# Loading and splitting the first two weight blocks of a projection in another order

**Trace summary.** The page is one execution under the profiler, slowest core; times in us unless marked ns, Lnnn a source line. Parts: engine busy times, 40 slices in busy tenths (PEclk is TensorE's granted clock), DMA queues, the critical chain, the costliest instruction groups (busy, mean ns, idle before and its releaser), DMA issues. The chain is left out here.

```text
span 2612.8 us, 37654 instructions
## 1 busy us (share of the span) xinstructions
PE 2481.3 (95%) x13982; PEld 2142.4 (82%) x13982; DVE 1927.5 (74%) x3156; ACT 1394.0 (53%) x2501; POOL 730.9 (28%) x718
## 2 busy tenths in 40 slices
PE   8999979999999999999989977999999997999998
PEld 6887779999999888889966655878888777888887
DVE  4799888889888899969548876777776667544343
ACT  3677657767677672224335664555555556322222
POOL 1010324433334334436527773212111011000000
PEclk9999989999999999999999998999999999999999
DMA  7330063322323533377444644321110037622220
GB/s 266 107 102 4 1 217 97 94 88 91 94 82 107 193 95 102 95 262 247 144 128 146 196 168 141 87 61 50 45 45 25 21 112 238 202 85 85 97 97 25
DMA packets 227251, 296.59 MB, mean 114 GB/s; under 512 B 29044, under 2 KB 182396, under 8 KB 225277
## 3 DMA queue, kind: packets, MB, share of 16 engines
q1 hardware_dynamic: 204717, 222.31, 27.2%
q0 software_dynamic: 22352, 71.88, 7.8%
HBM read 183.93 MB, written 110.20 MB: 113 GB/s over the span
## 5 line engine op out<-in xcount | busy, mean ns | idle before, releaser
L871 PE MATMUL PS<-project_xh,project_wh 128*128 128x384 f32 (+1 forms) x1168 | 417.6, 358 | 2.4 <-ACT project_wh L884 2.4
L871 PE MATMUL PS<-project_xl,project_wh 128*128 128x384 f32 (+1 forms) x1168 | 417.2, 357 | 0.0
L871 PE MATMUL PS<-project_xh,project_wl 128*128 128x384 f32 (+1 forms) x1168 | 417.1, 357 | 0.0
L983 DVE TENSOR_SCALAR_CACHE_REDUCE spare_spare<-all_S,project_cand 128x768 bf16<-128x768 f32 (+8 forms) x288 | 291.9, 1038 | 0.0
L2311 ACT CAST attend_pth<-PS 128x512 fp32r<-128x512 f32 x272 | 156.0, 582 | 222.3 <-PE PS L2124 221.4
L2446 DVE TENSOR_TENSOR attend_ptl<-PS,attend_pth 128x512 fp32r<-128x512 f32 x272 | 185.4, 688 | 109.5 <-ACT attend_pth L2311 108.7
L871 PEld LDWEIGHTS PS<-project_xh,project_wh 128*128 128x128 f32 x1168 | 219.6, 188 | 21.2 <-ACT project_wh L884 2.6
L871 PEld LDWEIGHTS PS<-project_xh,project_wl 128*128 128x128 f32 x1168 | 219.7, 188 | 18.9
L871 PEld LDWEIGHTS PS<-project_xl,project_wh 128*128 128x128 f32 x1168 | 219.6, 188 | 19.0
L941 POOL TENSOR_TENSOR project_wl<-project_raw,project_wh 128x1024 fp32r<-128x1024 f32 x80 | 209.2, 2636 | 32.6 <-ACT project_wh L884 32.4
L2218 PE MATMUL PS<-out_high_wh,out_mh 128*128 128x512 f32 x544 | 213.4, 392 | 0.0
(11 more groups left out here) (351 smaller groups left out, 6035.8 us busy)
## 6 DMA issues: line engine op xcount, KB each, us to landing
project_raw<-in_w_in SPq DMA_DIRECT2D x80, 512.0 KB, 4.0
featT<-project_st POOLq DMA_DIRECT2D x90, 192.0 KB, 2.5
all_S<-featT SPq DMA_DIRECT2D x12, 1024.0 KB, 5.7
x_parts<-index_s_x POOLq DMA_DIRECT2D x10, 1024.0 KB, 7.1
ssd_x<-x_tok SPq DMA_DIRECT2D x17, 512.0 KB, 5.0
ssd_gate_and_g<-gate_s SPq DMA_DIRECT2D x17, 512.0 KB, 6.2
y_ssd<-ssd_gate_and_g SPq DMA_DIRECT2D x17, 512.0 KB, 3.1
out_mix<-y_ssd SPq DMA_DIRECT2D x17, 512.0 KB, 3.8
```

Of the source, the lines that this page charges most:

```text
L871: last = nc.tensor.matmul(PS[:, r % 8, 0:w], lhsT, rhs, start=(k == 0 and j == 0), stop=(k == KT - 1 and j == 2))
L983: v.tensor_scalar(spare[:, o:o + L], tile_scores(j), bound(j), None, op, ALU.add, accum_out=into[:, j:j + 1]).then_inc(counted, 1)
```

**Starting point.**

| | us |
|---|---|
| time before, median of 3 (lowest, highest) | 2607.44 (2605.79, 2614.89) |
| the profiled execution's own time | 2614.77 |
| its span | 2612.8 |
| PE busy | 2481.3 (95%) |
| DVE busy | 1927.5 (74%) |
| ACT busy | 1394.0 (53%) |
| POOL busy | 730.9 (28%) |

**Task.**

```python
h = jnp.einsum('bld,de->ble', x, w_in)          # d = 1024, e = 5720
z_s, xbc, dtr, q, k, v, z_a, qi, ki, wi = jnp.split(h, cuts, axis=-1)
dt = jax.nn.softplus(dt_raw + dt_bias);  a_neg = -jnp.exp(a_log)
# later: indexer scores, the top-k keys of each query (k = 256 for prompts), attention over those,
# SSD scan, output projection, layer norm
```

**Change tried.** The loads are issued in another order and without waits between them: half blocks of block 0, pieces of x (two, two and four contraction tiles), and block 1, whose raw halves go into `st`, the staging buffer of results. The loads of `dt_bias` and `a_log` come behind these. VectorE makes the four low parts of blocks 0 and 1, counted on the semaphore `w_first`; GpSimd's counter `w_lo` begins with block 2. On ScalarE the four casts stand ahead of the softplus, on VectorE the four subtractions do. TensorE's first four results are made in five steps, each with waits of its own.

```diff
@@ -643,8 +643,9 @@
         count, want, above, room = (m(n, [P, NSEL]) for n in ("count", "want", "above", "room"))
 
         raw_in = [sem("raw_in0"), sem("raw_in1")]
-        w_hi, w_lo = sem("w_hi"), sem("w_lo")
-        x_in, x_first = [sem(f"x_in{i}") for i in range(3)], sem("x_first")
+        w_hi, w_lo, w_first = sem("w_hi"), sem("w_lo"), sem("w_first")
+        second_in = [sem("second_in0"), sem("second_in1")]
+        x_in, x_first = [sem(f"x_in{i}") for i in range(3)], [sem("x_first0"), sem("x_first1")]
         proj, proj_out = sem("proj"), sem("proj_out")
         st_out = [nc.alloc_semaphore(name=f"st_out{i}") for i in range(8)]
         step, counted, sel = sem("step"), sem("counted"), sem("sel")
@@ -739,6 +740,10 @@
 
             return len([r for r in range(upto) if slot(r) == i])
 
+        def second(kh):
+
+            return st[:, 2 * kh:2 * kh + 2, :].rearrange("p a c -> p (a c)").rearrange("p (k c) -> p k c", c=2 * P)
+
         def staged(r):
 
             i, n = slot(r), outs[r][5] // P
@@ -780,32 +785,36 @@
                     for t in tiles:
                         sp.wait_ge(sel, 2 + 5 * (SEL.index(t) + 1))
                         sp.dma_start(b.masks[:, SOFF[t]:SOFF[t] + keys_of(t)], mask_at(t)).then_inc(signal, 16)
-                for dst, src in ((dtb, "dt_bias"), (aneg, "a_log")):
-                    sp.dma_start(dst[:, :], b.ins[src].partition_broadcast(P)).then_inc(dt_in, 16)
-
                 def load_weights(blk, kh):
                     c = cols[blk % len(cols)]
                     sp.dma_start(raw[:, kh], b.w_rows[:, 4 * kh:4 * kh + 4, c:c + 2 * P]).then_inc(raw_in[kh], 16)
 
-                def load_first_x(kh):
-                    kk, w = slice(4 * kh, 4 * kh + 4), even_pieces(HW)[0][1]
+                def load_first_x(k0, k1, landed):
+                    kk, w = slice(k0, k1), even_pieces(HW)[0][1]
                     for i in range(2):
-                        sp.dma_start(xp[i][:, kk, 0:w].bitcast(F32), b.x_parts[i, :, kk, 0:w]
-                                     ).then_inc((x_first, x_in[0])[kh], 16)
+                        sp.dma_start(xp[i][:, kk, 0:w].bitcast(F32), b.x_parts[i, :, kk, 0:w]).then_inc(landed, 16)
+
+                def load_second(kh):
+                    sp.dma_start(second(kh), b.w_rows[:, 4 * kh:4 * kh + 4, cols[1]:cols[1] + 2 * P]
+                                 ).then_inc(second_in[kh], 16)
                 load_weights(0, 0)
+                load_first_x(0, 2, x_first[0])
+                load_second(0)
+                load_first_x(2, 4, x_first[1])
                 load_weights(0, 1)
-                load_first_x(0)
-                sp.wait_ge(w_lo, 1)
-                load_weights(1, 0)
-                load_first_x(1)
-                sp.wait_ge(w_lo, 2)
-                load_weights(1, 1)
+                load_first_x(4, 8, x_in[0])
+                load_second(1)
+                for dst, src in ((dtb, "dt_bias"), (aneg, "a_log")):
+                    sp.dma_start(dst[:, :], b.ins[src].partition_broadcast(P)).then_inc(dt_in, 16)
                 load_x(0, (1, 2))
                 for blk in range(2, NBLK):
                     if blk == NBLK // 2 + 2:
                         load_x(1, (0, 1))
                     for kh in range(2):
-                        sp.wait_ge(w_lo, 2 * blk + kh - 1)
+                        if blk == 2:
+                            sp.wait_ge(w_first, 1 + 2 * kh)
+                        else:
+                            sp.wait_ge(w_lo, 2 * (blk - 3) + kh + 1)
                         load_weights(blk, kh)
                     if blk == CONV_FROM:
                         store_masks(LOWS, mask_st[0])
@@ -824,30 +833,28 @@
             @block.tensor
             def _(pe):
                 w = outs[0][5]
-                for kh in range(2):
-                    pe.wait_ge((x_first, x_in[0])[kh], 32)
-                    for f in range(4):
-                        if f % 2 == 0:
-                            pe.wait_ge(w_hi, f + kh + 1)
-                            pe.wait_ge(w_lo, f + kh + 1)
-                        for k in range(4 * kh, 4 * kh + 4):
+                for landed, half, fs, ks in ((x_first[0], 1, (0, 1), (0, 1)), (x_first[1], 1, (0, 1), (2, 3)),
+                                             (x_first[1], 2, (2, 3), (0, 1, 2, 3)), (x_in[0], 3, (0, 1), (4, 5, 6, 7)),
+                                             (x_in[0], 4, (2, 3), (4, 5, 6, 7))):
+                    pe.wait_ge(landed, 32)
+                    pe.wait_ge(w_first, half)
+                    for f in fs:
+                        for k in ks:
                             for j, (a, x) in enumerate(PARTS):
                                 last = nc.tensor.matmul(PS[:, f, 0:w], wp[a][:, f // 2, k, (f % 2) * P:(f % 2 + 1) * P],
                                                         xp[x][:, k, 0:w], start=(k == 0 and j == 0),
                                                         stop=(k == KT - 1 and j == 2))
-                        if kh:
+                        if ks[-1] == KT - 1:
                             last.then_inc(proj, 1)
                 r = 4
                 for blk in range(NBLK):
                     hf = blk // len(cols)
-                    pe.wait_ge(w_hi, 2 * blk + 2)
-                    pe.wait_ge(w_lo, 2 * blk + 2)
+                    wait(pe, w_lo, 2 * (blk - 2) + 2)
                     while r < used[blk]:
                         _, n, kind, i, c0, w = outs[r]
                         own = hf * len(cols) + n
                         if own > blk and c0 == 0 and i == 2:
-                            pe.wait_ge(w_hi, 2 * own + 2)
-                            pe.wait_ge(w_lo, 2 * own + 2)
+                            wait(pe, w_lo, 2 * (own - 2) + 2)
                         wait(pe, proj_out, r - 7)
                         if kind == "x":
                             pe.wait_ge(silu_done, i + 1)
@@ -880,7 +887,7 @@
                         if blk >= 2:
                             act.wait_ge(proj, used[blk - 2])
                         for kh in range(2):
-                            act.wait_ge(raw_in[kh], 16 * (blk + 1))
+                            act.wait_ge(raw_in[kh], 16 * blk)
                             nc.scalar.copy(wp[0][:, blk % 2, 4 * kh:4 * kh + 4, :], raw[:, kh]).then_inc(w_hi, 1)
 
                 def silu(f):
@@ -890,6 +897,11 @@
                     dst = acc[f % 3] if f < XF else b.BC[:, f - XF, :]
                     nc.scalar.activation(dst, acc[f % 3], ACT.Silu).then_inc(silu_done, 1)
                 ac = nc.scalar.activation
+                for kh in range(2):
+                    act.wait_ge(raw_in[kh], 16)
+                    nc.scalar.copy(wp[0][:, 0, 4 * kh:4 * kh + 4, :], raw[:, kh]).then_inc(w_hi, 1)
+                    act.wait_ge(second_in[kh], 16)
+                    nc.scalar.copy(wp[0][:, 1, 4 * kh:4 * kh + 4, :], second(kh)).then_inc(w_hi, 1)
                 act.wait_ge(pre_v, 1)
                 ac(sp_e[:], b.dt, ACT.Abs).then_inc(pre_a, 1)
                 act.wait_ge(pre_a, 1)
@@ -897,8 +909,6 @@
                 act.wait_ge(pre_v, 2)
                 ac(sp_l[:], sp_u[:], ACT.Ln).then_inc(pre_a, 1)
                 ac(aneg[:, :], aneg[:, :], ACT.Exp).then_inc(pre_a, 1)
-                high(0)
-                high(1)
                 r, q = 0, 0
                 for blk in range(NBLK):
                     while r < used[blk]:
@@ -941,8 +951,6 @@
                             nc.gpsimd.tensor_tensor(wp[1][:, blk % 2, 4 * kh:4 * kh + 4, :], raw[:, kh],
                                                     wp[0][:, blk % 2, 4 * kh:4 * kh + 4, :], ALU.subtract
                                                     ).then_inc(w_lo, 1)
-                low(0)
-                low(1)
                 r = 0
                 for blk in range(NBLK):
                     while r < used[blk]:
@@ -989,6 +997,14 @@
                     dve.wait_ge(counted, (n + 1) * len(DIRECT))
                     dve.wait_ge(summed, (n + 1) * len(SUM))
 
+
+                for kh in range(2):
+                    dve.wait_ge(w_hi, 2 * kh + 1)
+                    v.tensor_tensor(wp[1][:, 0, 4 * kh:4 * kh + 4, :], raw[:, kh],
+                                    wp[0][:, 0, 4 * kh:4 * kh + 4, :], ALU.subtract).then_inc(w_first, 1)
+                    dve.wait_ge(w_hi, 2 * kh + 2)
+                    v.tensor_tensor(wp[1][:, 1, 4 * kh:4 * kh + 4, :], second(kh),
+                                    wp[0][:, 1, 4 * kh:4 * kh + 4, :], ALU.subtract).then_inc(w_first, 1)
 
                 dt, NTL = b.dt, TILES + 1
                 dve.wait_ge(dt_in, 32)
```

**Predicted.** The prediction took TensorE's waits for data at the projection's start and for block 2's low parts as deciding: 5.5 us gained, 9 given back, 3 us slower, giving 2610 us, range 2600 to 2619.

**After the run.** Change in run time: +0.26%.

| | before | after |
|---|---|---|
| median, us (lowest to highest of 9 runs each) | 2611.63 (2605.79 to 2614.89) | 2617.26 (2614.56 to 2621.53) |
| ratio after to before, 95% interval | | 1.0026 (1.0018 to 1.0034) |
| traced execution: its own time, its span, us | 2614.77, 2612.8 | 2619.05, 2617.0 |

By the ratio the kernel got slower by about 0.26%, 6.8 us (4.7 to 8.9). In the traced executions the stage ahead of the projection ends at different times, so everything is counted here from the last product of that stage, where TensorE falls idle: 351.19 - 14.77 = 336.42 us before, 343.54 - 9.78 = 333.76 us after.

A forecast was written before the change was run, and what follows sets the result against it.

The forecast's parts named there:

- The early start: At the projection's beginning, TensorE's first product was to move from 351.19 to near 346 us, gaining some 5 us.
- The low parts on VectorE: At the projection's beginning, a low part was to take about 1 us on VectorE instead of 2.4, coming in time.
- The gap of 0.54 us ahead of the second half of the contraction: TensorE's gap before the second half was to go too, bringing the gain from some 5 us to 5.5.
- The search: VectorE's selection, behind four low parts and the softplus, was to begin near 367 us instead of 354.28, 13 us later.
- the 7 us that had been put in: VectorE's softplus was put at 7 us instead of 11.2, without GpSimd subtracting during two of its steps.
- The chain from the late sum to the end of block 2's low parts: Behind the third pass's first sum on ScalarE, at 399.4 us, 8.4 us of chain were to end at 408.
- the wait: TensorE was to reach block 2 at 399 us and wait about 9 us for its low parts.
- the rest of the search's delay is absorbed: After the wait at block 2, later passes were to follow TensorE's schedule and absorb the rest of VectorE's 13 us.
- 5.5 gained, 9 given back, 3 us slower: The whole effect: TensorE's 5.5 us gain at the projection's start less about 9 us waiting at block 2.

**Why the prediction was right in its mechanism and short in its sum.**

The main cause of the slower time is the wait of 8.11 us at the beginning of block 2. TensorE had come there 4.3 us sooner than before, and left 3.8 us later. The wait goes back to VectorE. With four subtractions and the softplus ahead of it, the search for the selection threshold began 12.9 us later; ScalarE's queue has the first sum of the search's third pass ahead of a copy of a result, and the casts of block 2's weights behind that copy. With that one sum moved behind the copy, and the search as late as ever, the wait was 2.10 us and the ratio to the kernel before 0.9992 (0.9981 to 1.0002) instead of 1.0026 (1.0018 to 1.0034).

Point by point:

- The early start was forecast as some 5 us and was 5.0: TensorE's first product came 9.78 us after it fell idle instead of 14.77. The low parts on VectorE took 1.23 us each, where about 1 was assumed, and the first of them ended together with the load: the trace puts the start down to it.
- The gap of 0.54 us ahead of the second half of the contraction went, as forecast. A new wait of 1.54 us for the next piece of x was not foreseen: TensorE had moved forward, and a transfer whose bytes lie behind all of both blocks' weights had not moved as far. TensorE was 6.1 us ahead where that wait began: the two gains, and some 0.6 us more since only 11 of its first products were slow (over 0.45 us), and 16 before. So 4.3 us were gained on the way to block 2 and not 5.5: 68.00 us from falling idle to readiness for block 2 before, (405.58 - 8.11) - 333.76 = 63.7 after.
- The search was forecast 13 us later, and was 12.9. A page of the Trainium skill, SBUF — State Buffer, in its section "SBUF: two separate sides", says that VectorE and GpSimd share a pair of ports as an exclusive lock, so that a VectorE operation with two SBUF inputs waits for a GpSimd operation that reads SBUF and started first. The traces agree: the softplus's two last products over 128x272 took 2.62 and 2.49 us before, while GpSimd subtracted, and 0.44 us each after, when it did not. The softplus without GpSimd took 7.0 us from its first step to the first compare (357.57 to 364.57), the 7 us that had been put in.
- The chain from the late sum to the end of block 2's low parts was forecast as 8.4 us, and the wait as about 9; they were 8.9 (396.62 to 405.52) and 8.11. The chain grew because GpSimd's two subtractions took 5.50 us instead of 4.76. The page PSUM — Partial Sum Buffer of the Trainium skill says under "Engine vs sequencer instructions" that ScalarE's queue is strictly first in, first out; here ScalarE sat idle for 3.27 us ahead of the sum while the copy behind it had its result ready.
- That the rest of the search's delay is absorbed held as far as the interval tells (0.9981 to 1.0002, some 2.7 us to either side): with the sum behind the copy the search still starts late, and the loss is gone all the same. With six more compares ahead of the search, which put it off by a further 7.6 us, TensorE's wait at block 2 grew by 7.55 us, though: there the chain has no slack left. That kernel took 1.0059 (1.0046 to 1.0072) of the time before.

The step that failed is the sum, "5.5 gained, 9 given back, 3 us slower". Its terms measure 4.3 and 8.1, so 3.8 us. That this comes so near the forecast is partly luck, since the gain was put 1.2 us too high and the loss 0.9. And the sum lacked a third term, the clock: of the 8.11 us of idling the last 3.6, and the first products behind them, fall into a stretch of 7 us in which the granted clock was 0.51, the 1.2 GHz level for nearly all of it. Those products lost another 1.6 us. That makes 5.4 of the 6.8 us (4.7 to 8.9). The remaining 1.4 us are within what the interval leaves open. In the traces TensorE of the kernel after makes up 4.1 us in the stages up to 1300 us and loses 5.5 again behind, mostly in stretches at half clock that stand in one trace and not in the other; their cause stays open.

The forecast time itself, 2610 us, was put on top of the first median, 2607.44. Over nine runs the kernel before took 2611.63, so 4.2 of the 7.3 us between forecast and measurement (2617.26) lie in that base. The time is inside the range of 2600 to 2619, near its upper end; three of the nine runs after the change lie above 2619.

The change's own idea holds. With the softplus put into the 5.85 us in which VectorE waited for the last half block, and the sum behind the copy, there was no wait at block 2, and the kernel took 0.9984 (0.9972 to 0.9997) of the time before, about 4 us less (0.8 to 7.3).

**What to carry to other kernels.**

Where an engine's queue mixes two jobs at fixed places, moving work on the engine that feeds one job moves the other too: look up the first instruction of the fed job that stands ahead of something TensorE needs, and count the chain from there. Before putting a short side job behind a load that comes last, look whether the engine idles ahead of that load; the job may fit there at little cost (here at most a wait of 1.65 us for what is made from that load). A fixed schedule that was laid out against one start time has to be laid out again when either of the two starts is moved.

**What the runs showed of the hardware.**

A wait of 8.11 us cost more than itself: TensorE's granted clock fell to half during it and stayed there for the first products behind it (0.51 from 402 to 409 us; 0.52 us instead of 0.33 for one), which cost 1.6 us. Behind a wait of 15.66 us it was 2.7 us. Behind a wait of 2.10 us in the same place it stayed at 1.00. Small operations of VectorE waited for GpSimd as well: in the run with one sum moved behind a copy, two over 128x15, each with two inputs in SBUF, took 2.39 and 2.26 us beside GpSimd's two subtractions. The same two took 0.17 us each in the kernel after, where GpSimd was idle then.

With the loads issued with no wait between them, the core moved 365 to 366 GB/s from 341 to 364 us; before, where an issue waited for a low part, the rate fell to 120 and then 40 GB/s for two slices of 1.75 us each (349 to 353 us).
